# Sharing the issue of expert-weight chunks between SyncE and ScalarE in a layer with 32 experts

### What does this kernel compute?

```python
D_MODEL = 1024; SEQ = 256; N_EXPERTS = 32; TOP_K = 4; D_FF = 1024

def moe(h, w_router, b_router, w_up, b_up, w_down, b_down):
    t = h.reshape(B * L, D)
    logits = (t @ w_router + b_router).astype(jnp.float32)
    top_val, top_idx = lax.top_k(logits, TOP_K)
    top_w = jax.nn.softmax(top_val, axis=-1)
    gates = jnp.einsum('nk,nke->ne', top_w, jax.nn.one_hot(top_idx, N_EXPERTS))
    for e in range(N_EXPERTS):
        u = t @ w_up[e] + b_up[e]                    # (256, 2048)
        glu = jnp.minimum(u[:, 0::2], 7.0)
        lin = jnp.clip(u[:, 1::2], -7.0, 7.0)
        a = glu * jax.nn.sigmoid(1.702 * glu) * (lin + 1.0)
        out = out + gates[:, e:e + 1] * (a @ w_down[e] + b_down[e])
    return out
```

### What does the change do?

SP now issues only the chunks at even places of each group of six, each after the same wait as before. The odd ones are issued by ACT, on its own DMA queue, at two points of its own program: behind the up passes of expert q (its last sigmoid) the chunks 7, 9 and 11 of expert q+1 and chunk 1 of expert q+2, and behind the down passes of expert q the chunks 3 and 5 of expert q+2. Their places are free by then, since ACT has itself waited for TensorE's last up or down pass. ACT's loop over the experts is written out three times per turn, as the place of a chunk depends on the expert's number modulo 3; the last two experts have fewer loads behind them. The chunks that are loaded ahead of the loops (all 12 of expert 0, the chunks 0 to 5 of expert 1) are issued as before.

```diff
--- before.py
+++ after.py
@@ -371,7 +371,7 @@
 
                 last = sp.value_load(lasts[0:1, owner:owner + 1] if isinstance(owner, int) else
                                      lasts[0:1, bass.ds(owner, 1)], min_val=0, max_val=MAXI - 2)
-                for n in range(GROUP):
+                for n in range(0, GROUP, 2):
                     c = GROUP * g + n
                     freed = GROUP * (1 - g) + n
                     if freed < KT:
@@ -1122,18 +1122,43 @@
             ac.wait_ge(sem("route_mm"), routed("turned_gate"))
             act_fn(gateT, bank[2][0:32, 0:T], ACT.Copy).then_inc(sem("rows_ready"), 1)
             ac.wait_ge(sem("list_ready"), 3)
-            with ac.Fori(0, E) as q:
+
+            def chunk(e, c, where):
+
+                src = wexp[bass.ds(e, 1), c].rearrange("a p n -> (a p) n")
+                ac.dma_start(chunks[:, where * 2048:where * 2048 + 2048],
+                             src).then_inc(place_loaded(where)[0], 16)
+
+            def expert(q, s, follow):
+
+
                 first, end = (ac.value_load(bounds[0:1, bass.ds(q + n, 1)], min_val=n,
                                             max_val=MAXI - 1) for n in range(2))
                 with ac.Fori(first, end) as i:
                     ac.wait_ge(sem("glu_ready"), i + 1)
                     act_fn(sg, glu, ACT.Sigmoid, scale=ALPHA).then_inc(sem("sg_ready"), 1)
+                if follow:
+                    e = ac.value_load(order[0:1, bass.ds(q + 1, 1)], min_val=0, max_val=E - 1)
+                    for n in (1, 3, 5):
+                        chunk(e, GROUP + n, place(s + 1, GROUP + n))
+                if follow > 1:
+                    e = ac.value_load(order[0:1, bass.ds(q + 2, 1)], min_val=0, max_val=E - 1)
+                    chunk(e, 1, place(s + 2, 1))
                 with ac.Fori(first, end) as i:
                     ac.wait_ge(sem("spread_turned"), i + 1)
                     ac.wait_ge(sem("scattered"), i + 1)
                     act_fn(back, half(1, 1), ACT.Copy).then_inc(sem("back_ready"), 1)
                     ac.wait_ge(sem("down_used"), 4 * i + 4)
                     act_fn(ysb, half(2, 0), ACT.Copy).then_inc(sem("y_ready"), 1)
+                if follow > 1:
+                    for n in (3, 5):
+                        chunk(e, n, place(s + 2, n))
+
+            with ac.Fori(0, E // 3) as m:
+                for s in range(3):
+                    expert(3 * m + s, s, 2)
+            expert(E - 2, 0, 1)
+            expert(E - 1, 1, 0)
             act_fn(csil[:, 2, 0:1], eps, ACT.Sqrt)
             for k in range(KT):
                 ac.wait_ge(sem("x2_ready"), k + 1)
```

### Where does the old version spend its time?

One profiled execution on the slowest core, in us unless ns is written; L12 is line 12 of the kernel. 1 busy time (PEld: TensorE's weight loads), 2 busy tenths in 40 slices (PEclk: granted clock), 3 DMA queues, 4 the chain that ended last, 5 costly groups with the idle time before them and its releaser, 6 DMA issues.

```text
span 1452.0 us, 29210 instructions
## 1 busy us (share of the span) xinstructions
PE 1270.6 (88%) x11134; PEld 665.4 (46%) x11135; DVE 373.4 (26%) x1046; ACT 243.7 (17%) x417; POOL 24.6 (2%) x17
## 2 busy tenths in 40 slices
PE   7999999999999999966876788697889889879985
PEld 2888787878888434321211133131323314314332
DVE  6300335921112422221211122131122212213223
ACT  3001932111200311101010111011111111111111
POOL 2000000000030000000000000000000000000000
PEclk9999999999999899988888899798889979979998
DMA  9812445544456589999999999999999999999895
GB/s 371 332 66 87 140 152 210 198 144 182 136 199 264 204 346 396 422 422 422 422 422 422 422 422 422 422 421 422 420 422 421 422 422 422 421 422 414 352 422 241
DMA packets 69142, 482.50 MB, mean 332 GB/s; under 512 B 7692, under 2 KB 9197, under 8 KB 11150
## 3 DMA queue, kind: packets, MB, share of 16 engines
q1 hardware_dynamic: 68300, 479.29, 81.1%
q10 hardware_dynamic: 674, 2.37, 0.5%
q0 software_dynamic: 128, 0.26, 0.0%
HBM read 480.84 MB, written 1.05 MB: 332 GB/s over the span
## 4 chain that ended last, share of the span: by engine, by line
PE 48%; DMA 21%; SPq 19%; DVE 5%; issue 3%; ACT 3%; DVEq 0%
DMA mem<-in_wexp 19%; SPq L336 17%; PE bank L422 16%; PE bank L846 12%; PE bank L879 6%; PE bank L432 5%; DMA mem<-in_wmix 2%; PE bank L789 2%; PE bank L803 1%; SPq L372 1%; ACT L999 1%; PE bank L454 1%; PE bank L796 1%; PE bank L694 1%; PE bank L659 1%
## 5 line engine op out<-in xcount | busy, mean ns | idle before, releaser
L846 PE MATMUL bank<-mem 128*32 128x512 f32 x3264 | 444.3, 677 | 105.9 <-DMA mem<-in_wexp 102.6
L846 PEld LDWEIGHTS bank<-mem 128*32 128x32 f32 x3264 | 98.7, 116 | 419.0 <-DMA mem<-in_wexp 250.7
L422 PE MATMUL bank<-mem 128*128 128x256 f32 x1280 | 281.0, 380 | 0.2 <-DVE mem L1235 0.2
L422 PEld LDWEIGHTS bank<-mem 128*128 128x128 f32 x1280 | 242.0, 190 | 38.8 <-issue 6.9
L879 PE MATMUL bank<-mem 128*32 128x256 f32 x3264 | 196.9, 385 | 40.6 <-DMA mem<-in_wexp 22.7
L879 PEld LDWEIGHTS bank<-mem 128*32 128x32 f32 x3264 | 97.0, 110 | 133.9 <-issue 52.4
L1610 DVE TENSOR_SCALAR mem<-bank 128x256 f32<-128x256 f32 x51 | 21.6, 424 | 444.3 <-PE bank L846 444.3
L1130 ACT ACTIVATE mem<-mem 128x256 f32<-128x256 f32 x51 | 21.3, 417 | 467.5 <-DVE mem L1610 467.5
L1130 ACT ACT_TABLE_LOAD x51 | 65.4, 1283 | 44.2 <-issue 43.9
L432 PE MATMUL bank<-mem 128*128 128x256 f32 x320 | 69.7, 379 | 0.0
L432 PEld LDWEIGHTS bank<-mem 128*128 128x128 f32 x320 | 60.7, 190 | 9.1 <-issue 0.8
(11 more groups left out here) (287 smaller groups left out, 709.7 us busy)
## 6 DMA issues: line engine op xcount, KB each, us to landing
mem<-in_wexp SPq DMA_DIRECT2D x384, 1024.0 KB, 26.0
mem<-in_wmix SPq DMA_DIRECT2D x68, 1024.0 KB, 7.3
mem<-in_xt SPq DMA_DIRECT2D x4, 512.0 KB, 5.4
mem<-in_window SPq DMA_DIRECT2D x1, 1024.0 KB, 9.7
out_t<-mem SPq DMA_DIRECT2D x8, 128.0 KB, 1.8
mem<-in_cons ACTq DMA_DIRECT2D x1, 769.5 KB, 12.7
mem<-in_bup ACTq DMA_DIRECT2D x3, 256.0 KB, 7.4
mem<-in_hw SPq DMA_DIRECT2D x1, 512.0 KB, 7.7
```

Of the source, the lines that this page charges most:

```text
L422: last = mm(half(j, m), w[:, k, m * P:m * P + P], rhs[:, k, :], start=(k == 0), stop=(k == KT - 1))
L846: last = mm(bank[0][32 * q:32 * q + 32, :], xe[:, k, :], w[:, q * 512:q * 512 + 512], start=False, stop=(k == KT - 1))
```

### How long did it take before?

| | before |
|---|---|
| time, median of 3 runs (lowest to highest) | 1454.49 us (1454.18 to 1456.68) |
| time of the profiled execution | 1453.84 us |
| its span | 1452.0 us |
| PE busy | 1270.6 us (88%) |
| DVE busy | 373.4 us (26%) |
| ACT busy | 243.7 us (17%) |
| DMA moved | 482.50 MB, mean 332 GB/s |
| loads of expert chunks | 384 of 1024 KB, all issued by SP, median 26.0 us from issue to landing |
| loads of mixer weights | 68 of 1024 KB, median 7.3 us |

### Did it help?

Change in run time: +0.42%.

| | before | after |
|---|---|---|
| time, median of 5 runs (lowest to highest) | 1454.49 us (1453.86 to 1456.68) | 1461.50 us (1459.96 to 1462.41) |
| ratio to before, 95% interval | | 1.0042 (1.003 to 1.0053) |
| profiled execution, and its span | 1453.84 us, 1452.0 us | 1462.41 us, 1460.3 us |
| loads of expert chunks, median to landing | SP 384, 26.0 us | SP 201, 25.8 us; ACT 183, 27.6 us |

The change makes the kernel slower by 0.42%, about 6 us by the ratio and 7.0 us by the two medians.

The account below looks back on a forecast made before the run. The prediction took the DMA engines to set the pace; +5 us at most times for late odd chunks, less where the ring evens the queues, and up to 1 us at the end summed to about +4 us: 1458.5 us, range 1451 to 1467.

Parts of the forecast that it names:

- The DMA engines set the pace, and no byte is removed: Steady stretch: DMA engines move 422 GB/s, so a 1 MB chunk costs 2.48 us whoever issues it; bytes unchanged.
- The issues on ACT cost nothing on the path: ACT's program: six issues per expert, about 3 us of an engine with room, add 0 us on the path.
- The even queue gets ahead: Expert near 1300 us: even chunks stay some two ahead, TensorE gets its odd one about 5 us later, at most times.
- The late issue in the up pass makes the lead: Expert's last up pass: odd places are refilled only when it has ended, 7.11 us or up to 2.9 chunks later.
- The discount and the tail: From +5 us: less where the ring fills and evens the queues; up to 1 us more for two last chunks landing together.
- The way to the other side: Loading, roughly 870 us: two queues keep the engines 0.5% fuller than one, which would give 1450 us; faster 0.15.

### Why was the prediction right, and where it was not?

**The main cause.** The kernel became slower, by a ratio of 1.0042 (1.003 to 1.0053), from 1454.5 to 1461.5 us, because ACT issues the odd chunks only when a pass has ended, later than their places come free: chunk 7 of the second expert at 514.5 us in one trace, where SP alone had issued it at 508.1 us. With ACT issuing them inside the last pass, on the same two queues, the kernel took 1455.53 us against 1454.21 us of the kernel before on the same chip, a ratio of 1.0008 (0.9998 to 1.0018): the loss is gone within the interval, and nothing is gained. The path: while the odd chunks are not yet issued, the DMA engines load even ones (in the first trace chunks 8 and 10 of the second expert and chunk 0 of the third landed at 516.3, 518.8 and 522.8 us, and then chunk 7 of the second at 524.6); from then on both queues get half of the engines, so the even ones stay ahead; TensorE takes the chunks in order and waits for the odd ones, which come every 4.97 us, instead of for every chunk each 2.49 us. At the expert with four items this makes the last up chunk 3.9 to 6.0 us later in the two traces of the changed kernel.

**The DMA engines set the pace, and no byte is removed: right.** In the steady stretch they moved 422 GB/s before and after, at a share of 1.01. By the Trainium skill, DMA: Bandwidth & Descriptors, section "Issuing engines are not separate DMA queues", DMAs issued from several engines run on the same 16 DMA engines, and a second issuer saves only its sequencer's time. The unchanged 422 GB/s agrees with it.

**The issues on ACT cost nothing on the path: right.** One took 0.34 us in the median. SP's own fell from 1.83 to 0.33 us, so the 1.83 us are read as a full queue that had held SP back. For the last up pass and the four down passes of the expert with four items TensorE took 30.1 us for the same work both times.

**The even queue gets ahead, by some two chunks, and this shows at the expert near 1300 us as 5 us: right in kind, and near in size by luck.** The prediction took 2 x 2.48 = 5 us there for the order of the chunks alone. Chunk 7 came 6.0 us late in one trace, of which 1.2 us lay ahead of the first late issue, so 4.8 us, and 3.9 us in the other. But the order made only a part of it. Between 475 and 600 us, where the first experts with several items leave the DMA engines idle for a part of the time, the engines moved less than before: 321 GB/s in the first trace and 325 GB/s in the other, where it was 332. That is (332 - 321) / 422 x 125 = 3.3 us, with the 1.2 us in it, and (332 - 325) / 422 x 125 = 2.1 us. So every later chunk came at least 2.1 us late, which the prediction had at nothing, and 2.7 and 1.8 us are left for the order. That is about one chunk and not two: chunk 8 landed 0.4 us ahead of chunk 7 in one trace and 1.2 us behind it in the other, where it had been 2.5 us behind. The steady 4.97 us between odd chunks shows that each queue got half of the engines. By the Trainium skill, DMA: Bandwidth & Descriptors, section "Queues, rings and completion order", each engine goes round between the queues it has work for, packet by packet. The equal halves agree with that.

**The late issue in the up pass makes the lead: too narrow.** The prediction rested on the 7.11 us of an up pass alone. With those chunks issued promptly and only 3 and 5 left behind the down pass, the kernel still was 0.24% slower (1.0015 to 1.0034), and with only the down group prompt also 0.24% (1.0013 to 1.0034). Each group by itself is enough to bring the even queue ahead: chunk 7 was 4.6 us late with the late down group and 2.45 us with the late up group. Each of these is one execution (the first of them took 7.2 us more in the span than the trace of before, the medians differ by 3.2 us), so which group shifts it more is not shown. The 7.11 us were too short a delay, too: where TensorE waits for its chunks an up pass took some 20 us, from 631.49 us on, and the odd chunks were issued at 653.13 us, about 17 us after the first of their places had come free. There the engines still moved 422 GB/s, as loads lay in the queues for some 26 us.

**The discount and the tail: too small a sum.** From 5 us and up to 1 us more the prediction came down to +4 us, as it expected the ring to even the queues out where it fills up. It was 6 to 7 us. No run shows such a discount. These are the changed kernel's stretches in which the engines stand idle for a part of the time (us; busy us of PE, PEld, DVE, ACT, POOL; PEclk; DMA share; GB/s):

```profile
475.00:600.00 125.00, 117.78 (x1321) 51.53 (x1323) 39.14 (x149) 19.91 (x43) 0.00 (x0) 0.95 0.80 321
...
1300.00:1400.00 100.00, 92.38 (x1134) 39.03 (x1138) 27.60 (x90) 12.13 (x24) 0.00 (x0) 0.98 0.92 379
```

and those of the kernel before:

```profile
475.00:600.00 125.00, 118.80 (x1350) 52.31 (x1348) 41.10 (x155) 25.46 (x48) 0.00 (x0) 0.96 0.81 332
...
1300.00:1400.00 100.00, 96.16 (x1186) 40.18 (x1186) 28.48 (x93) 17.47 (x29) 0.00 (x0) 1.00 0.95 394
```

Between them, from 600 to 1300 us, both moved 422 GB/s. So the loads lose 3.3 us in the first stretch, 1.2 us of them not the change's, and (394 - 379) / 422 x 100 = 3.6 us in the second. This is the profile of the changed kernel over the end of the loads (in the same columns):

```profile
1425.00:1440.00 15.00, 8.89 (x70) 2.02 (x62) 1.51 (x5) 0.42 (x1) 0.00 (x0) 0.87 1.01 421
1440.00:1452.00 12.00, 9.70 (x113) 6.35 (x112) 4.79 (x13) 5.61 (x13) 0.00 (x0) 1.00 0.07 27
```

and this is the kernel before:

```profile
1425.00:1440.00 15.00, 10.28 (x131) 4.43 (x128) 4.17 (x12) 3.25 (x7) 0.00 (x0) 0.93 0.61 253
1440.00:1452.00 12.00, 3.60 (x16) 2.79 (x16) 7.13 (x15) 3.05 (x8) 0.00 (x0) 0.82 0.26 87
```

Before, (421 - 253) / 421 x 15 = 6.0 us of the first stretch are without loads, after it none, and after it (27 x 12) / 421 = 0.8 us of loads lie in the second (the 87 GB/s of before there are the output's 8 stores of 128 KB). So the loads end 6.8 us later, as the 3.3 and 3.6 us above say. The remaining 1.4 us of the 8.2 us are TensorE's: before, the last expert's down chunks are used as they land, the last one at 1436.11 us, 3.8 us ahead of the final norm; after, the odd chunk 7 of the up product is taken only at 1437.16 us, and the whole down pass of 3.66 us stands behind it, in one block from 1441.67 us:

```profile
1437.16 1.07 PE L846 MATMUL bank<-mem 128*32 128x512 f32 x8 [1.42 <-DMA mem<-in_wexp]
...
1441.67 3.66 PE L879 MATMUL bank<-mem 128*32 128x256 f32 x64 [0.50 <-DVE mem L1652]
```

The prediction had up to 1 us for this and saw it in the last two down chunks; it is rather the last up chunk. The sum is 2.1 + 3.6 + 1.4 = 7.1 us, and the medians are 7.0 us apart.

**The way to the other side, two queues that keep the engines fuller by 0.5%: not so.** The rate stayed at 422 GB/s, and with prompt issue on two queues the time was that of one queue.

### What carries over to other kernels?

When one stream of loads that is used in order is split over two queues, each must be issued as promptly as the other: the queue that starts first stays ahead as long as both have work, and the reader pays for the lead of the wrong chunks, here 0.42%. The engines lost time only near the experts with several items, whose last passes TensorE runs through without waiting for loads and where the issue came 2 to 7 us late; behind passes that wait for their chunks it came some 17 us late and the engines stayed full. Before moving issues to another engine, see whether the first issuer is short of time at all: an issue of 1.83 us in a saturated stretch against 0.33 us at the least is read here as a full queue, and relieving it gave nothing. The loss does not grow in proportion: with the issue at the ends of the up and the down pass it was 6 to 7 us, and with all six odd chunks behind the down pass 80 us. How far the ring reaches probably sets where the loss turns steep, but its length was not varied.

### What was not expected of the hardware?

Two queues, prompt, deliver as regularly as one: a chunk every 2.48 us, one at a time and in the order of the chunks, although each queue is served at half the rate. In pairs they come only after one queue has got ahead. And the table loads of ACT's sigmoid fell from 51 to 17 when its loop was written out three times per turn (1283 ns each, in the rows of the kernel after and before, in this order), which moved nothing: the kernel with prompt issue on two queues has 17 of them too and took the time of the kernel before, and ACT is busy for 14% of the span:

```profile
L1139 ACT ACT_TABLE_LOAD x17 | 21.8, 1283 | 25.3 <-issue 25.2
```

```profile
L1130 ACT ACT_TABLE_LOAD x51 | 65.4, 1283 | 44.2 <-issue 43.9
```
